# The beginning of a two-block transformer kernel: order of the loads, four modulation units unsplit, modulation applied in halves

### What is the reference?

```python
def modulate(h, shift, scale):
    return h * (1.0 + scale) + shift

mod = jax.nn.silu(c) @ w_ada[l] + b_ada[l]              # w_ada: 1024 x 6144
sh1, sc1, gt1, sh2, sc2, gt2 = jnp.split(mod[:, None, :], 6, axis=-1)
mod_c = jax.nn.silu(c_ctx) @ w_ada[l] + b_ada[l]
shc1, scc1, gtc1, shc2, scc2, gtc2 = jnp.split(mod_c, 6)

h = modulate(rmsnorm(x, g_norm1[l]), sh1, sc1)
hc = modulate(rmsnorm(ctx, g_norm1[l]), shc1, scc1)
cq, ckv, kpe, rq, rk, rv, rg = split_proj(h @ w_in[l])
cq_c, ckv_c, kpe_c, rq_c, rk_c, rv_c, rg_c = split_proj(hc @ w_in[l])
...   # latent attention, retention, output projection, convolutional FFN, then a second block
```

### What was edited?

The rows of x are loaded first, on the queue of the weights, and squared and scaled ahead; the context follows the second chunk. The chunks come in the order 0, 2, 1, 3, so that the shift and scale of the first half of the columns are known after two; pairs 0 and 1 of x, then of the context, are transposed and modulated then, pairs 2 and 3 after the other two chunks. Four of the sixteen units are not split: TensorE multiplies the fp32 unit as landed by an fp32 tile `c_full` that has `silu(c)` and `silu(c_ctx)` in two columns and zeros elsewhere (zeroed by GpSimd). `cq` uses one bank instead of two, and its two units stand around the first two of `rk`; `rk` comes ahead of `ckvpe`. On VectorE the decay tables and the rotation of `rk` come ahead of the scaling of `mem`, `ckv` and `ckvc`. The diff, cut:

```diff
-ADA_ORDER = [0, 1, 2, 3]
+ADA_ORDER = [0, 2, 1, 3]
+
+
+START_ORDER = ([(f"ada{p}", n) for p in ADA_ORDER for n in range(4)]
+               + [("cq", 0), ("rk", 0), ("rk", 1), ("cq", 1), ("rk", 2), ("rk", 3)])
+DIRECT = (("ada0", 0), ("ada0", 1), ("ada1", 0), ("ada3", 0))
...
+    for name, n in START_ORDER:
+        _, kind, kt, nk, cols, sources = by_name[name]
+        add_unit(name, n * nk, nk, cols, sources, kind)
...
-        TURNS = [("x1", KD, True), ("ctx", KD, True), ("mem", KD, True), ("cq", 2, True), ("ckv", 2, True),
+        TURNS = [("x1", KD, True, (0, 1)), ("ctx", KD, True, (0, 1)), ("x1", KD, True, (2, 3)),
+                 ("ctx", KD, True, (2, 3)), ("mem", KD, True), ("cq", 2, True), ("ckv", 2, True),
...
-            def ada_steps(p):
+            def ada_steps(p, b):
                 name = f"ada{p}"
                 use = (name, 0)
-                claim(use, p)
-
-                def step(k, use, hi, lo, first, last):
-                    pe.matmul(ps(use)[:, :], c_parts[:, k, :], hi, start=first, stop=False)
-                    return pe.matmul(ps(use)[:, :], c_parts[:, k, :], lo, start=False, stop=last)
-
-                yield from panel(name, [use], step)
-
-            def ada(p):
-                run(ada_steps(p))
+                o = claim(use, b)
+                place[("end", name)] = place[use]
+                us = units_of[name]
+                for u in us:
+                    first_k, nk = units[u][1:3]
+                    if direct[u]:
+
+                        pe.wait_ge(c_full_ready, 2)
+                        pe.wait_ge(raw_landed[u % NRAW], landed[u])
+                        w = unit_view(raw[u % NRAW], u).rearrange("p (k n) -> p k n", k=nk)
+                        for kk in range(nk):
+                            k = first_k + kk
+                            ins = pe.matmul(o[:, :], c_full[:, k, :], w[:, kk, :], start=k == 0, stop=k == KD - 1)
+                        ins.then_inc(direct_used, 1)
+                    else:
+                        pe.wait_ge(c_lo_ready, 2)
+                        pe.wait_ge(unit_ready, ready_count[u])
+                        slot = split_of[u] % NSPLIT
+                        hi = unit_view(w_hi[slot], u).rearrange("p (k n) -> p k n", k=nk)
+                        lo = unit_view(w_lo[slot], u).rearrange("p (k n) -> p k n", k=nk)
+                        for kk in range(nk):
+                            k = first_k + kk
+                            pe.matmul(o[:, :], c_parts[:, k, :], hi[:, kk, :], start=k == 0, stop=False)
+                            ins = pe.matmul(o[:, :], c_parts[:, k, :], lo[:, kk, :], start=False, stop=k == KD - 1)
+                        if u == us[-1]:
+                            fill(ins, use)
+                        else:
+                            ins.then_inc(w_used, 1)
+                    yield
...
-            for p in range(4):
-                ada(p)
-                if p:
-                    ada_spread(p - 1)
-                else:
-                    for g in range(1, len(VEC_GROUPS)):
-                        turn_vectors(g)
-            ada_spread(3)
-            turn("x1")
+            def cq_steps():
+
+                use = ("cq", 0)
+                claim(use, 4)
+
+                def step(k, use, hi, lo, first, last):
+                    for t in range(T):
+                        x = slice(t * P, (t + 1) * P)
+                        ins = three(ps(use)[:, t * TOK:(t + 1) * TOK], hT_hi[:, k, x], hT_lo[:, k, x], hi, lo,
+                                    first and t == 0, last, True)
+                    return ins
+
+                yield from panel("cq", [use], step, turn_before("x1"))
 
             cT = (hcT_hi, hcT_lo)
-            cq = rows_steps("cq", hT_hi, hT_lo, turn_before("x1"), b=0)
+            ada0, ada2, ada1, ada3 = (ada_steps(p, n) for n, p in enumerate(ADA_ORDER))
+            next(ada0)
+            next(ada0)
+            run(ada0)
+            turn_vectors(1, 5)
+            next(ada2)
+            next(ada2)
+            ada_spread(0, 5)
+            turn("x1", None, range(2), (6, 7))
+            run(ada2)
+            next(ada1)
+            ada_spread(2, 5)
+            run(ada1)
+            next(ada3)
+            turn("ctx", None, range(2), (6, 7))
+            ada_spread(1, 5)
+            run(ada3)
+            turn("x1", None, range(2, 4), (6, 7))
+            cq = cq_steps()
             next(cq)
-            turn("ctx")
+            ada_spread(3, 5)
+            rk = rows_steps("rk", hT_hi, hT_lo, turn_before("x1"), cT, b=0, ctx_before=turn_before("ctx"))
+            next(rk)
+            turn("ctx", None, range(2, 4), (6, 7))
+            next(rk)
+            for g in range(2, len(VEC_GROUPS)):
+                turn_vectors(g, 5)
             run(cq)
-            rows_panel("ckvpe", hT_hi, hT_lo, turn_before("ctx"), cT, b=4)
-            rk = rows_steps("rk", hT_hi, hT_lo, None, cT, b=0)
-            for _ in range(3):
-                next(rk)
+            run(rk)
+            rows_panel("ckvpe", hT_hi, hT_lo, None, cT, b=4)
+            rv = rows_steps("rv", hT_hi, hT_lo, None, cT, b=0)
+            next(rv)
             turn("mem")
-            run(rk)
-            rows_panel("rv", hT_hi, hT_lo, None, cT, b=4)
-            rows_panel("rq", hT_hi, hT_lo, b=0)
-
-            for name in ("cq", "ckv", "ckvc"):
-                turn(name)
+            run(rv)
+            rows_panel("rq", hT_hi, hT_lo, b=4)
+
+            for name, b in (("cq", 6), ("ckv", 7), ("ckvc", 0)):
+                turn(name, banks=(b, b))
             rows_panel("rg", hT_hi, hT_lo, b=2)
...
+            for t in range(T):
+                sp.dma_start(res[:, t, :], a["x"][t * P:(t + 1) * P, :]).then_inc(in_x, 16)
             for u, (name, k0, nk, cols, sources) in enumerate(units):
                 slot = u % NRAW
                 if u >= NRAW:
 
-                    sp.wait_ge(unit_ready, u - NRAW + 1)
+                    v = u - NRAW
+                    if direct[v]:
+                        sp.wait_ge(direct_used, direct_count[v])
+                    else:
+                        sp.wait_ge(unit_ready, ready_count[v])
...
+                if u == last_unit["ada2"]:
+                    sp.dma_start(in_ctx[:, :, :], a["ctx"].rearrange("(t p) d -> p t d", p=P)).then_inc(in_ctxx, 16)
...
-            act.dma_start(in_ctx[:, :, :], a["ctx"].rearrange("(t p) d -> p t d", p=P)).then_inc(in_ctxx, 16)
-            act.dma_start(res[:, :, :], a["x"].rearrange("(t p) d -> p t d", p=P)).then_inc(in_x, 16)
...
+            act.wait_ge(in_x, 16 * T)
+            square("x1", 0, 0, res[:, 0, :])
...
-            feed_units(4)
+                free(act.activation(modrow[:, n % 2, :], ps(use)[:, :], ACT.Copy), use)
+
+            feed_units(5)
+            scale_row("x1", res[:, 1, :], row[:, 1, :])
+            feed_units(6)
+            ada(0)
+            feed_units(8)
             act.wait_ge(in_ctxx, 16)
             square("ctx", 0, 0, in_ctx[:, 0, :])
-            feed_units(6)
+            feed_units(10)
+            ada(2)
             square("ctx", 0, 1, in_ctx[:, 1, :])
-            feed_units(7)
-            ada(0)
-            feed_units(8)
-            act.wait_ge(in_x, 16)
-            square("x1", 0, 0, res[:, 0, :])
-            feed_units(10)
-            square("x1", 0, 1, res[:, 1, :])
             feed_units(11)
+            turn("x1", None, range(2))
+            feed_units(12)
+            scale_row("ctx", in_ctx[:, 1, :], in_ctx[:, 1, :])
+            feed_units(14)
             ada(1)
-            feed_units(13)
-            scale_row("ctx", in_ctx[:, 1, :], in_ctx[:, 1, :])
-            feed_units(15)
-            ada(2)
-            scale_row("x1", res[:, 1, :], row[:, 1, :])
-            feed("ada3")
+            turn("ctx", None, range(2))
+            feed_units(17)
             ada(3)
-            turn("x1")
-            turn("ctx")
+            feed_units(18)
+            turn("x1", None, range(2, 4))
+            feed_units(19)
+            turn("ctx", None, range(2, 4))
 
             ready(act, ("turn", "x1", 3))
             act.dma_start(row[:, :, :], a["mem_2"].rearrange("(t p) d -> p t d", p=P)).then_inc(in_mem, 16)
 
             feed("cq")
...
+            for i in range(2):
+                dve.tensor_copy(c_full[:, :, 64 * i:64 * i + 1], csilu[:, i, :].unsqueeze(2)).then_inc(c_full_ready, 1)
...
+            def gains_of(p):
+
+                some = slice(4 * p, 4 * p + 4)
+                gain_column(0, modc[:, 8:16], "g_norm1", [("spread", p), ("spread", 2 + p)], some)
+                gain_column(2, modx[:, 8:16], "g_norm1", [], some)
+                settle()
+
+            variance("x1")
+            feed_units(5)
+            scale_rows("x1", [res[:, 0, :]], [row[:, 0, :]])
+            columns(1)
+            feed_units(6)
+            spread(0)
+            feed_units(8)
+            spread(2)
+            gains_of(0)
```

(188 more changed lines are left out.)

55 lines of the change are left out of this document (13 added, 42 removed).

### What does the profiler show before the change?

One profiled execution on the slowest core, in us unless ns is written; L12 is line 12 of the kernel. 1 busy time (PEld: TensorE's weight loads), 2 busy tenths in 40 slices (PEclk: granted clock), 3 DMA queues, 4 the chain that ended last, 5 costly groups with the idle time before them and its releaser, 6 DMA issues. The chain is left out here.

```text
span 906.6 us, 12639 instructions
## 1 busy us (share of the span) xinstructions
PE 844.7 (93%) x4846; PEld 724.5 (80%) x4846; DVE 603.3 (67%) x938; ACT 461.7 (51%) x731; POOL 16.2 (2%) x21
## 2 busy tenths in 40 slices
PE   4889998799999999999998999989999899999996
PEld 2688787667899999998788977768977688888785
DVE  4856986979777877775566657557555755555444
ACT  5746355245546666663444575445554544444342
POOL 0001000000000000000000000000000000000000
PEclk9899999999999999999998999989999899999999
DMA  9932583446565555556556543215524366565541
GB/s 340 355 135 80 163 266 96 135 139 213 183 212 183 180 180 182 185 185 207 169 161 237 163 146 133 70 50 184 185 70 137 102 190 186 185 186 190 176 159 47
DMA packets 103508, 152.86 MB, mean 169 GB/s; under 512 B 6506, under 2 KB 55702, under 8 KB 103448
## 3 DMA queue, kind: packets, MB, share of 16 engines
q1 hardware_dynamic: 101160, 145.48, 49.7%
q10 hardware_dynamic: 2288, 6.57, 1.9%
HBM read 150.97 MB, written 1.05 MB: 168 GB/s over the span
## 5 line engine op out<-in xcount | busy, mean ns | idle before, releaser
L1904 DVE TENSOR_TENSOR w_lo<-raw,w_hi 128x1024 fp32r<-128x1024 f32 (+1 forms) x244 | 293.8, 1213 | 175.2 <-ACT w_hi L1386 174.6
L1386 ACT ACTIVATE w_hi<-raw 128x1024 fp32r<-128x1024 f32 (+1 forms) x244 | 253.4, 1048 | 205.2 <-PE bank L708 141.8
L706 PE MATMUL bank<-w_hi,hT_hi 128*128 128x512 f32 (+2 forms) x400 | 159.1, 398 | 9.3 <-DVE hT_lo L1967 3.7
L708 PE MATMUL bank<-w_hi,hT_lo 128*128 128x512 f32 (+2 forms) x400 | 155.6, 389 | 0.0
L707 PE MATMUL bank<-w_lo,hT_hi 128*128 128x512 f32 (+2 forms) x400 | 155.5, 389 | 0.0
L783 PE MATMUL bank<-hT_hi,w_hi 128*128 128x256 f32 x512 | 146.5, 286 | 4.2 <-DVE w_lo L1904 4.2
L784 PE MATMUL bank<-hT_lo,w_hi 128*128 128x256 f32 x512 | 146.1, 285 | 0.0
L785 PE MATMUL bank<-hT_hi,w_lo 128*128 128x256 f32 x512 | 146.1, 285 | 0.0
L783 PEld LDWEIGHTS bank<-hT_hi,w_hi 128*128 128x128 f32 x512 | 99.7, 195 | 4.6 <-issue 3.4
L784 PEld LDWEIGHTS bank<-hT_lo,w_hi 128*128 128x128 f32 x512 | 99.7, 195 | 0.0
L785 PEld LDWEIGHTS bank<-hT_hi,w_lo 128*128 128x128 f32 x512 | 99.6, 194 | 0.0
(11 more groups left out here) (329 smaller groups left out, 1196.7 us busy)
## 6 DMA issues: line engine op xcount, KB each, us to landing
raw<-w_up_dram SPq DMA_DIRECT2D x132, 256.0 KB, 3.1
raw<-w_ada_dram SPq DMA_DIRECT2D x48, 512.0 KB, 4.7
raw<-w_down_dram SPq DMA_DIRECT2D x44, 512.0 KB, 4.3
raw<-w_in_dram SPq DMA_DIRECT2D x40, 512.0 KB, 4.5
raw<-w_gate_dram SPq DMA_DIRECT2D x44, 256.0 KB, 2.9
raw<-w_out_dram SPq DMA_DIRECT2D x16, 512.0 KB, 3.3
raw<-wk_x_dram SPq DMA_DIRECT2D x8, 512.0 KB, 4.4
raw<-wv_x_dram SPq DMA_DIRECT2D x8, 512.0 KB, 3.3
```

Source lines behind the costliest of these rows:

```text
L706: pe.matmul(o, xh, yh, start=first, stop=False, skip_group_check=skip)
L708: return pe.matmul(o, xl, yh, start=False, stop=last, skip_group_check=skip)
L1386: act.activation(unit_view(w_hi[n % NSPLIT], u), unit_view(raw[u % NRAW], u), ACT.Copy).then_inc(w_hi_ready, 1)
L1904: dve.tensor_tensor(unit_view(w_lo[n % NSPLIT], u), unit_view(raw[u % NRAW], u), unit_view(w_hi[n % NSPLIT], u).bitcast(F32), ALU.subtract ...
```

### What were the times without the change?

| | |
|---|---|
| median of 3 runs | 907.94 us (904.25 to 908.57) |
| profiled execution | 908.4 us, span 906.6 us |
| TensorE matmul busy | 844.7 us, 93% of the span |
| VectorE busy | 603.3 us, 67% |
| ScalarE busy | 461.7 us, 51% |
| loads and stores | 152.86 MB, mean 169 GB/s |

### What happened to the run time?

The kernel now needs 1.7% more time.

The changed kernel takes 922.3 us (median of 4 runs, 919.98 to 923.43), the kernel before 906.22 us in the same comparison: ratio 1.0167, 95% interval 1.0131 to 1.0202. It is 16 us slower, where 11 us less had been predicted.

What follows compares the result with a forecast made beforehand. The prediction took loads to bound the kernel up to 45 us, then TensorE. Its terms, 7.5 + 2 + 1 + 1 = 11 to 12 us, less about 1 us of spread and new waits, gave 897 us, range 891.5 to 903.

Steps and rivals of the forecast that it cites:

- the change doesn't shorten the loads; the modulation should end some 2 us earlier: Loads up to 45 us: modulation, x and context still take about 30 us at 350 GB/s; modulation ends 2 us earlier.
- the gap between modulation and cq: TensorE, 37.7 to 46.4 us: only eight transposes of x, about 1 us, remain before cq; gain 7.5 us.
- Two smaller terms of 1 us each: Half of the 1.91 us of context transposes moves into the idle stretch; the 1.22 us wait at ckvpe goes.
- the gain is kept later, since VectorE's waits there follow TensorE: 60 to 182 us: VectorE waits mostly for ScalarE's split, which follows TensorE, so it shifts along and the gain stays.
- The order that was suspected for the other side: Around 91 to 114 us: new order of rk, ckvpe and rotations makes VectorE late, TensorE waits, 913 us; slower overall 0.05.
- they run slower, but in time that the loads own: Modulation: the unsplit matmuls run slower on TensorE, but in time the loads take anyway; no size given.

### Why was the prediction wrong?

- **Main cause.** The change put steps that wait for TensorE (spreads, and the modulation of half of x and of the context) ahead of splits in the lists of VectorE and ScalarE. An engine does its list in order, so weights that had landed stayed unsplit, their raw buffers stayed taken, and the loads stopped: 5 GB/s from 32 to 34 us. The last matmul of the modulation started at 51.8 us instead of 37.3. Three runs show it from both sides. With nothing but the order of VectorE's and ScalarE's lists changed, so that splits stand ahead of such waits up to the second unit of cq, the kernel took 912.2 us instead of 922.3: 10.1 of the 16.1 us. With no half applied early and the splits ahead of the waits, the loads, the unsplit units and the order of the panels in place, the modulation's last matmul came at 39.2 us and the kernel took 913.4 us. The kernel before, with little changed but that each spread is done one unit behind its chunk and awaited ahead of the next splits, went from 906.3 to 911.7 us, its modulation 5 us later.

- **The step that failed: "the change doesn't shorten the loads; the modulation should end some 2 us earlier".** Its last matmul came 14.5 us later. The step took the loads' 30 us as a floor and as the length too. The bytes are the same, but a ring of six buffers goes on loading only as long as its readers free it. The profile before showed the transfer engines full because VectorE's list there had each spread one chunk behind its product, with 1.4 us of waits for spreads, all behind the modulation's last matmul; after the change it waited 18.5 us, 12.4 of them ahead of it. The diff of the lists had to be read for what stands behind each wait, not only for what was moved forward.

- **The step that held: the gap between modulation and cq.** Predicted to shrink by 7.5 us; from the start of the last modulation matmul to the first of cq it shrank from 9.1 to 1.7 us, 7.4 us, and what is left is the eight transposes that were forecast. The gap closed, but its beginning moved 14.5 us back, so the first matmul of cq came 7.1 us later than before (53.55 against 46.43 us). Two smaller terms of 1 us each came about as such: half of the context's transposes moved ahead of the end of the modulation (40.62 us), and the 1.22 us wait for the context's modulation is gone; other waits took its place.

- **That the gain is kept later, since VectorE's waits there follow TensorE.** That failed too: another 8.9 us went between the first cq and the transposes of cq's rows, where the chain of splits is the same. VectorE waited 6.09 us for the last spread with the first unit of rk unsplit behind it, and the second unit of cq stood behind a wait for vectors; TensorE idled 2.12 and 1.91 us. With these two splits moved ahead of the waits the stretch took 82.4 us instead of 90.5 (81.6 in the kernel before). Half of those 8.1 us is TensorE's idling, the other half its busy time, 83.3 us against 79.2, and that is the clock: soon after the 2.12 us of idling, passes of 512 columns come 0.43 us apart up to 63.5 us (granted clock 0.50) and then 0.23 us apart (1.00). The Trainium skill ("TensorE: Matmul & The Clock Gate", section on the HAM clock gate) says that the throttled state is the default and that activity releases it; the trace agrees, with these spacings at 1.2 and 2.4 GHz. Some 1.6 us of the clock's part is by our estimate not from these two waits: behind another wait of 2.0 us, which both kernels have, it fell in the one and not in the other.

- **The order that was suspected for the other side.** The prediction's strongest way to a slower kernel was the new order of rk and ckvpe, with VectorE late around 91 to 114 us. That was a small part at most: TensorE waited for VectorE 2.9 us there, against 1.6 us before, and with this order kept and only two splits moved, 8.1 us of the 8.9 us came back.

- **The unsplit units: "they run slower, but in time that the loads own".** They do run slower. Here is the last unsplit unit in TensorE's timeline, behind passes of a split one, and then the line that sums up all such instructions of the trace (their number, shortest, median and longest in ns, first and last start):

```profile
38.21 0.40 PE L889 MATMUL bank<-w_lo,c_parts 128*128 128x512 f32 x1
38.45 0.40 PE L888 MATMUL bank<-w_hi,c_parts 128*128 128x512 f32 x1
38.68 0.39 PE L889 MATMUL bank<-w_lo,c_parts 128*128 128x512 f32 x1
38.91 1.88 PE L878 MATMUL bank<-raw,c_full 128*128 128x512 f32 x4
40.62 1.04 PE L836 MATMUL bank<-k,in_ctx 128*128 128x128 f32 x8
```

```profile
L878 PE MATMUL bank<-raw,c_full x16: 592/593/1222, 9.2 to 40.2; 128*128 128x512 f32 x16
```

  The kernel has eight such matmuls (two in each of four units) and the trace sixteen: each fp32 matmul stands there as two. So one unit took 1.71 us (38.91 to 40.62), 0.86 us a matmul, where the four passes of a split unit take 0.93 us at 0.23 us each, both at a granted clock of 1.00. That is 0.8 us more a unit, 3.1 us in all. Splitting them again in the changed kernel changed nothing (922.5 us), so there the time wasn't TensorE's to lose; where the early half was taken away it cost 7.5 us (920.9 against 913.4 us).

- **That a list is worked in order** is what the Trainium skill says too ("Perfetto Trace Analysis", section on the Tensor Engine instruction): "ACT/DVE/GPSIMD are strict FIFO". The trace agrees: a unit rounded by 27.2 us was finished by VectorE only from 32.01 us on, behind 5.56 us of idling for a spread and 2.6 us of work on x.

- **Still open.** The order of the lists gave back 10.1 of the 16.1 us; the other 6 us weren't taken apart. Without the early half the kernel is 7.3 us above the one before (913.4 against 906.1): its last modulation matmul comes 1.9 us late, its first cq 1.6 us and cq's rows 5.7 us. The load order, with x and the context on the queue of the weights, was never undone by itself. Nor is the price of the early half a fixed number: with all sixteen units split, taking it away brought only 922.5 to 920.9 us, because there ScalarE's copy of a chunk, awaited for 3.74 us ahead of three splits, stopped the loads (0 GB/s from 30.0 to 31.5 us). Moving splits ahead up to the end of the modulation alone gave 919.2 us, which its interval doesn't tell from the changed kernel; the modulation's last matmul, 5 us earlier, is a reading of the trace.

### What carries over to other kernels?

Where an engine frees the buffers of a load ring, work that waits for another engine can cost twice in its list: the wait itself, and the loads that stop behind it. Put the splits of everything that has landed ahead of such a wait, or keep the consumer one chunk behind its producer, as the kernel before did. A stage that "is bound by the loads" is so only as long as the readers keep up: before moving work into it, look for what stands behind each new wait.

### What did the runs show of the hardware?

- An fp32 matmul of 512 columns takes TensorE 0.86 us at a granted clock of 1.00 and stands in the trace as two instructions 0.43 us apart; a pass of 512 columns on split operands takes 0.23 us. A unit left unsplit costs TensorE 1.71 us instead of 0.93 us and spares 1.05 us of ScalarE and 1.21 us of VectorE.
- Idle waits of 1.6, 2.2, 2.1 and 0.55 us on VectorE, ahead of splits but for the last, came with 5.4 us more in a kernel of 906 us, though in the kernel before VectorE is busy only 28.9 of the first 45 us and the ring holds six units.
